# Block 2's gate rows: broadcast by TensorE from a scaled identity, in place of a round trip through DRAM

## The edit

The DRAM scratch, its store and loads, the transpose of `gac` and `grow` are removed. In their place VectorE multiplies the identity by each gate column (`diag`, eight 128x128 blocks), and TensorE multiplies a matrix of ones by it, which gives every partition the gate row; VectorE copies two banks of 512 columns to `gg`. This is done after `to_features`, for the mixer and for the feed-forward, once for each side, with five or two clock-keeping matmuls ahead of it on TensorE. GpSimd's first feed-forward product now waits for the last of these copies.

```diff
@@ -138,7 +138,6 @@
         mrow = sb("mrow", [P, 512])
         modg = sb("modg", [P, 2, 2, 8])
         gac = sb("gac", [P, 2, 2, 8])
-        grow = sb("grow", [32, P])
         gq1 = sb("gq1", [P, 2, ROPE])
         gmc = sb("gmc", [P, L, 2])
         gq2 = sb("gq2", [P, L, 2, HD])
...
@@ -285,7 +282,6 @@
             n = known.get(("n", kind) + key, 0)
             return (PSV if kind == "V" else PSS)[:, n % 4, :]
 
-        gate_dram = nc.dram_tensor("gate_scratch", [L, 32, P], F32, kind="Internal").ap()
         tab_dram = nc.dram_tensor("bias_scratch", [HEADS, 512], F32, kind="Internal").ap()
 
 
...
@@ -459,6 +455,7 @@
         hrn = w_at(H0 + 5504, HYW)
         ha = w_at(H0 + 5760, SEQ)
         hk = w_at(H0 + 6016, SEQ)
+        diag = w_at(T0 + 9984, KD, P)
 
         fg = view(S2, 0, 2, 512)
         fy = view(S2, 1024, 2, SEQ)
...
@@ -845,11 +842,20 @@
                 last = l == L - 1
                 nt = 2 if last else 4
                 ntok = nt * P
+                def gate_rows(which):
+                    for v in range(nt // 2):
+                        keep_clock("V", 2 if v else 5)
+                        pe.wait_ge(gate_diag, at("gate_diag", ph, which, v))
+                        for h in range(2):
+                            b = open_("V", ph, "gate", which, v, h)
+                            for k in range(4):
+                                ins = mm(b[:, k * P:(k + 1) * P], ones[:, :], diag[:, 4 * h + k, :])
+                            ins.then_inc(V_full, mark("V_full", ph, "gate", which, v, h))
+
                 to_features(ph + ("mix",), range(4), 1, MOD2[l]["start"], (3, 0, 3, 0) if l == 0 else (4, 0, 2, 3))
+                gate_rows(0)
                 have_features(ph + ("mix",), range(4), 2)
                 project_split(range(nt), [512] * nt, (ph, "q"))
-                pe.wait_ge(gate_cols, at("gate_cols", ph))
-                transposes("V", (ph, "gates"), [(gac[:, :, :, :].rearrange("p w s k -> p (w s k)"), slice(0, P))])
                 project_split(range(4), [512] * nt + [256] * (4 - nt), (ph, "kvf"))
                 for m in range(6):
                     tile_split(ntok, ph, "hy", m)
...
@@ -907,6 +913,7 @@
                 for c in range(2):
                     project_split(range(nt), [512] * nt, (ph, "out", c), tail=c == 1)
                 to_features(ph + ("ffn",), range(nt), 1, MOD2[l]["ffn"], (9, 0) if last else (9, 0, 0, 3))
+                gate_rows(1)
                 have_features(ph + ("ffn",), range(nt), 2)
                 ffn(ph, ntok, range(nt), act2)
                 modulation(1, MOD2[l]["end"])
...
@@ -953,7 +960,7 @@
                 if j == 0 and ph[0] == "b1":
                     gp.wait_ge(V_free, at("V_free", ph, "out", 1, 1))
                 if j == 0 and ph[0] == "b2":
-                    gp.wait_ge(residual_updated, at("residual_updated", ph, "mix", ntok // P - 1))
+                    gp.wait_ge(V_free, at("V_free", ph, "gate", 1, ntok // SEQ - 1, 1))
                 gp.wait_ge(V_free, at("V_free", ph, "up", j, 1))
                 gp.tensor_tensor(act[:, j, 0:ntok], cbuf(2 * j)[:, 0:ntok], cbuf(2 * j + 1)[:, 0:ntok], ALU.mult).then_inc(ffn_act, mark("ffn_act", ph, j))
 
...
@@ -1031,18 +1038,7 @@
                 ffn_products(gp, ("b1", l), SEQ, act1)
 
             for l in range(L):
-                ph = ("b2", l)
-                sides = 1 if l == L - 1 else 2
-                gp.wait_ge(V_free, at("V_free", ph, "gates"))
-                load(gate_dram[l], grow[:, :], "gate_stored", ph)
-                gp.wait_ge(gate_stored, at("gate_stored", ph))
-                for w, stage_ in enumerate(("mix", "ffn")):
-                    if w:
-                        gp.wait_ge(residual_updated, at("residual_updated", ph, "mix", 2 * sides - 1))
-                    elif l:
-                        gp.wait_ge(residual_updated, at("residual_updated", ("b2", l - 1), "ffn", 3))
-                    load(gg[:, 0:sides, :], gate_dram[l, 16 * w:16 * w + 8 * sides, :].rearrange("k p -> (k p)").rearrange("(o n) -> o n", o=1).to_broadcast([P, sides * D]), "gate_in", ph, stage_)
-                ffn_products(gp, ph, SEQ if l == L - 1 else 512, act2)
+                ffn_products(gp, ("b2", l), SEQ if l == L - 1 else 512, act2)
             gp.wait_ge(residual_updated, at("residual_updated", ("b2", L - 1), "ffn", 1))
             for t in range(NT):
                 load(out[0, t * P:(t + 1) * P, :], xs[:, t, :], "out_stored", "all")
...
@@ -1478,31 +1474,41 @@
                 for w, (pre, post) in enumerate((("g_pre_mix_2", "g_post_mix_2"), ("g_pre_ffn_2", "g_post_ffn_2"))):
                     gcols = [colp[:, COL[n] + 8 * l:COL[n] + 8 * l + 8].unsqueeze(1).to_broadcast([P, 2, 8]) for n in (pre, post)]
                     v.scalar_tensor_tensor(modg[:, w, :, :], modc[:, l, :, 24 * w + 8:24 * w + 16], 1.0, gcols[0], ALU.add, ALU.mult).then_inc(vector_step, step())
-                    ins = v.tensor_tensor(gac[:, w, :, :], modc[:, l, :, 24 * w + 16:24 * w + 24], gcols[1], ALU.mult)
-                    ins.then_inc(gate_cols, told("gate_cols", ph))
+                    v.tensor_tensor(gac[:, w, :, :], modc[:, l, :, 24 * w + 16:24 * w + 24], gcols[1], ALU.mult).then_inc(vector_step, step())
                 v.wait_ge(vector_step, steps[0])
                 v.tensor_copy(posf[:, 0:1], modg[:, 0, 0, 0:1]).then_inc(modulation_ready, told("modulation_ready", ph))
                 v.wait_ge(vector_step, steps[0])
+                def gate_rows(w):
+
+                    for s in range(nt // 2):
+                        if s:
+                            v.wait_ge(V_full, at("V_full", ph, "gate", w, s - 1, 1))
+                        for k in range(KD):
+                            ins = v.tensor_scalar(diag[:, k, :], ident[:, :], gac[:, w, s, k:k + 1], None, ALU.mult)
+                        ins.then_inc(gate_diag, told("gate_diag", ph, w, s))
+                        for h in range(2):
+                            v.wait_ge(V_full, at("V_full", ph, "gate", w, s, h))
+                            b = bank("V", ph, "gate", w, s, h)
+                            v.tensor_copy(gg[:, s, h * 512:(h + 1) * 512], b[:, :]).then_inc(V_free, told("V_free", ph, "gate", w, s, h))
+
                 def post(stage_, tiles):
 
                     for t in tiles:
                         v.wait_ge(sum_of_squares, at("sum_of_squares", ph, "post", stage_, t))
                         rms(rr[:, 4 + t:5 + t], ss[:, 4 + t:5 + t], D, SQD)
-                        v.wait_ge(gate_in, at("gate_in", ph, stage_))
                         v.scalar_tensor_tensor(mixo[:, t, :], mixo[:, t, :], rr[:, 4 + t:5 + t], gg[:, t // 2, :], ALU.mult, ALU.mult).then_inc(vector_step, step())
                         v.wait_ge(vector_step, steps[0])
                         v.tensor_tensor(xs[:, t, :], xs[:, t, :], mixo[:, t, :], ALU.add).then_inc(residual_updated, told("residual_updated", ph, stage_, t))
 
                 to_features(ph + ("mix",), range(4), lambda k, t: modg[:, 0, t // 2, k:k + 1],
                             lambda k, t: modc[:, l, t // 2, k:k + 1], (1, MOD2[l]["start"]))
+                gate_rows(0)
                 splits_to(first_piece[ph, "q"] + 3)
                 for t in range(0, nt, 2):
                     v.wait_ge(V_full, at("V_full", ph, "q", t))
                     b = bank("V", ph, "q", t)
                     v.tensor_copy(bqk[:, t, 0:8, :].rearrange("p (j g) d -> p g j d", g=2),
                                        b[:, :].rearrange("p (g j d) -> p g j d", g=2, d=HD)).then_inc(V_free, told("V_free", ph, "q", t))
-                v.wait_ge(V_full, at("V_full", ph, "gates"))
-                v.tensor_copy(grow[:, :], bank("V", ph, "gates")[0:32, 0:P]).then_inc(V_free, told("V_free", ph, "gates"))
                 splits_to(first_piece[ph, "kvf"] + 3)
                 for t in range(0, 4, 2):
                     v.wait_ge(V_full, at("V_full", ph, "kvf", t))
...
```

More of the change, by code:

```diff
@@ L219, in build @@
         gain1_in = sem("gain1_in")
-        gate_cols = sem("gate_cols")
-        gate_stored = sem("gate_stored")
-        gate_in = sem("gate_in")
+        gate_diag = sem("gate_diag")
         gqa_heads = sem("gqa_heads")
@@ L252, in build @@
                "exp_done": exp_done, "ffn_act": ffn_act, "filter_abs": filter_abs, "filter_ready":
-               filter_ready, "gain1_in": gain1_in, "gate_cols": gate_cols, "gate_stored": gate_stored, "gate_in": gate_in, "gqa_heads": gqa_heads,
+               filter_ready, "gain1_in": gain1_in, "gate_diag": gate_diag, "gqa_heads": gqa_heads,
                "head_squares": head_squares, "hyena_out": hyena_out, "hyena_prod": hyena_prod,
```

## What the kernel has to compute

```python
mod_x = (jax.nn.silu(c) @ w_mod[i] + b_mod[i])[:, None, :]
mod_c = (jax.nn.silu(c_ctx) @ w_mod[i] + b_mod[i])[None, None, :]
sh1, sc1, ga1, sh2, sc2, ga2 = jnp.split(mod_x, 6, axis=-1)
...
hx = rmsnorm_2(x, g_pre_mix[i]) * (1.0 + sc1) + sh1
...
x = x + ga1 * rmsnorm_2(mix_x, g_post_mix[i])
...
fx = rmsnorm_2(x, g_pre_ffn[i]) * (1.0 + sc2) + sh2
yx = conv_ffn_2(fx, w_up[i], w_ffn_conv[i], b_ffn_conv[i], w_down[i])
x = x + ga2 * rmsnorm_2(yx, g_post_ffn[i])
# the same for ctx with cga1 and cga2, unless the layer is the last
```

## The kernel as it stood

| | |
|---|---|
| time, median of 3 | 1887.71 us (1887.54 to 1888.54) |
| the profiled execution's own time | 1887.71 us |
| its span | 1885.9 us |
| TensorE (PE) busy | 1683.5 us, 89% |
| TensorE weight loads (PEld) busy | 1402.0 us, 74% |
| VectorE (DVE) busy | 1124.2 us, 60% |
| ScalarE (ACT) busy | 769.3 us, 41% |
| GpSimd (POOL) busy | 258.7 us, 14% |
| mean granted TensorE clock | 0.945 of full speed |

### Its profile

One profiled execution on the slowest core, in us unless ns is written; L12 is line 12 of the kernel. 1 busy time (PEld: TensorE's weight loads), 2 busy tenths in 40 slices (PEclk: granted clock), 3 DMA queues, 4 the chain that ended last, 5 costly groups with the idle time before them and its releaser, 6 DMA issues. The chain is left out here.

```text
span 1885.9 us, 25102 instructions
## 1 busy us (share of the span) xinstructions
PE 1683.5 (89%) x9680; PEld 1402.0 (74%) x9680; DVE 1124.2 (60%) x2151; ACT 769.3 (41%) x1248; POOL 258.7 (14%) x316
## 2 busy tenths in 40 slices
PE   6979899989798999889799789999999596979996
PEld 6657899876577998678557578888787384669984
DVE  5585677456857785553765755445333747577754
ACT  4444555334444454332144343333212432545542
POOL 2000011800002115200000001111630000001161
PEclk9989999999898999989989889999999798989998
DMA  7355566545449554523065433333222251136651
GB/s 220 117 178 157 161 186 190 179 153 168 142 158 271 161 161 166 192 72 91 23 213 161 127 90 104 89 99 103 83 96 89 90 144 52 46 101 183 187 186 48
DMA packets 265980, 256.37 MB, mean 136 GB/s; under 512 B 8777, under 2 KB 208717, under 8 KB 265606
## 3 DMA queue, kind: packets, MB, share of 16 engines
q1 hardware_dynamic: 262111, 244.66, 42.5%
q0 software_dynamic: 3104, 9.85, 1.6%
q10 hardware_dynamic: 647, 0.26, 0.1%
HBM read 253.64 MB, written 1.10 MB: 135 GB/s over the span
## 5 line engine op out<-in xcount | busy, mean ns | idle before, releaser
L1119 DVE TENSOR_TENSOR wL<-ring,wH 128x1024 fp32r<-128x1024 f32 (+2 forms) x364 | 452.3, 1248 | 336.5 <-ACT wH L1630 333.7
L1630 ACT ACTIVATE wH<-ring 128x1024 fp32r<-128x1024 f32 (+2 forms) x364 | 376.2, 1040 | 329.4 <-PE psv L541 317.4
L541 PE MATMUL psv<-hH,wH 128*128 128x256 f32 (+1 forms) x1504 | 473.2, 315 | 12.2 <-issue 12.2
L541 PE MATMUL psv<-hL,wH 128*128 128x256 f32 (+1 forms) x1504 | 471.2, 313 | 0.0
L541 PE MATMUL psv<-hH,wL 128*128 128x256 f32 (+1 forms) x1504 | 470.9, 313 | 0.0
L541 PEld LDWEIGHTS psv<-hH,wH 128*128 128x128 f32 x1504 | 290.0, 193 | 33.6 <-issue 17.8
L541 PEld LDWEIGHTS psv<-hH,wL 128*128 128x128 f32 x1504 | 289.9, 193 | 16.0
L541 PEld LDWEIGHTS psv<-hL,wH 128*128 128x128 f32 x1504 | 290.0, 193 | 15.7
L1719 ACT ACTIVATE scr<-psv,colp 128x256 f32<-128x256 f32 (+1 forms) x176 | 108.8, 618 | 328.5 <-PE psv L541 328.3
L541 PE MATMUL psv<-wH,hH 128*128 128x512 f32 (+2 forms) x468 | 186.0, 397 | 38.2 <-DVE wL L1119 26.5
L1227 DVE SCALAR_TENSOR_TENSOR scr<-psv,colp,scr 128x255 f32<-128x255 f32 (+1 forms) x176 | 96.5, 548 | 206.2 <-ACT scr L1719 206.0
(11 more groups left out here) (224 smaller groups left out, 1950.6 us busy)
## 6 DMA issues: line engine op xcount, KB each, us to landing
ring<-in_w_up SPq DMA_DIRECT2D x176, 512.0 KB, 5.2
ring<-in_w_mod SPq DMA_DIRECT2D x96, 512.0 KB, 4.7
ring<-in_w_down SPq DMA_DIRECT2D x88, 512.0 KB, 4.1
ring<-in_w_in SPq DMA_DIRECT2D x52, 512.0 KB, 4.7
ring<-in_w_out SPq DMA_DIRECT2D x32, 512.0 KB, 4.6
ring<-in_w_in SPq DMA_DIRECT2D x8, 384.0 KB, 4.1
ring<-in_w_in SPq DMA_DIRECT2D x8, 288.0 KB, 5.3
ring<-in_w_ukv SPq DMA_DIRECT2D x4, 512.0 KB, 4.0
```

The source lines that it names most:

```text
L541: return pe.matmul(o, a, b, start=start, stop=stop, skip_group_check=True)
L1119: v.tensor_tensor(lo, raw, hi.bitcast(F32), ALU.subtract).then_inc(piece_split, told("piece_split", p))
L1630: return ac.activation(o, i, ACT.Copy)
```

## On the chip

The kernel now needs 1.4% more time.

| | before | after |
|---|---|---|
| time, median | 1887.62 us (1887.27 to 1888.54) | 1913.66 us (1912.82 to 1914.12) |
| PE busy in the profiled execution | 1683.5 us | 1710.8 us |
| DVE busy | 1124.2 us | 1143.2 us |
| mean granted clock | 0.945 | 0.944 |
| span | 1885.9 us | 1914.0 us |

The kernel after takes 1.0137 times as long (95% interval 1.0119 to 1.0154): 26.0 us more, where +18 us was forecast. The profiled execution of after took 1916.09 us itself, 2.4 us over the median, and 3.3 us of its distance from before were already there ahead of the first place that changed; so its trace is compared piece by piece and not end to end.

The account below looks back on a forecast made before the run. VectorE was taken to set the pace at the four stage starts. Six rounds cost 23 us, less 1 for removals and 4 for clock: +18 us, 1906 us, range 1897 to 1913 us.

Parts of the forecast that it names:

- That VectorE's position sets the cost: At the four starts of mixer and feed-forward: VectorE's work between last hL and first wL moves the whole rest.
- The length of a round: Serial scalings, matmuls, last copy and handovers: 3.6 to 4.6 us less overlap, say 3.8 us; six rounds about 23 us.
- the matmuls: Eight 128x128 gate matmuls in a round on TensorE: 1.2 to 2.2 us, from four in 0.60 or 1.12 us.
- The scalings: VectorE's eight scalings of the identity in a round: about 1.4 us, from 1024 columns in 0.75 us in one instruction.
- What is given back: Removed gate transposes and narrow copies, under 1 us; clock recovered by added matmuls, 1 us a place, 4 us of 12.
- The removed trip through DRAM: Scratch stores and loads on GpSimd's queue: nobody on the path waited for them, so they return nothing.
- copies and handovers: In each round, the last copy on VectorE 0.68 us and handovers between the engines 0.3 us.

## Review

### Why the direction was right and the size was wrong

**The main cause.** Making the gate rows on chip put a serial chain of six rounds (VectorE scales the identity, TensorE multiplies, VectorE copies) between VectorE's last hL (the low parts of the features) and its first wL (the low parts of the weights), at the four starts of mixer and feed-forward. TensorE cannot start the projection before that wL. The distance from the last hL to the first matmul of the projection grew by 10.54, 10.54, 5.87 and 5.86 us, 32.8 us together. Some 7 us came back, mostly because the projections then ran at the full clock; the measured slowdown is 26.0 us (1887.62 to 1913.66 us).

**That VectorE's position sets the cost: right.** The forecast said that what VectorE does between its last hL and its first wL moves the rest of the kernel. With VectorE's scalings and two copies a round added alone to the kernel before, it took 19 us more (1905.49 against 1886.53 us) and TensorE's wait for wL grew from 3.96 to 9.01 us. With TensorE's matmuls added alone, with nothing to wait for, it took 2.8 us less (1883.69 us). The parts alone add up to 16 us, the whole change to 26.0 us: in it the two engines also wait for each other, VectorE 15.1 us for gate matmuls. So neither the 89% of TensorE nor the 27 us by which its busy time rose says where the cost is.

**The length of a round: this step failed.** It was put at 3.8 us, 23 us for six; measured were 32.8 us, 5.5 us a round (5.9 to 6.1 us for the first at each place, 4.4 us for the two that followed one). The failed term is the matmuls. Their price was taken from transposes of the same shape, four in 0.60 us at the full clock and 1.12 us at half of it, which made 1.2 to 2.2 us for a round's eight, and the sum of 3.8 us (less 1.4 for scalings, 0.68 for the copy, 0.3 for handovers) left them only 1.4 us. The trace after shows 16 matmul records for the eight, in 3.79, 3.79, 3.51 and 3.52 us in the first round at each place, ahead of which TensorE had idled 2.5 to 4.7 us, and 2.05 us in the two second rounds: 18.7 us in all, where the sum had 6 x 1.4 = 8.5. Two things make the difference. Four of the six bursts ran at half the clock (a granted 0.50 to 0.55, against 1.00 in the two second rounds). And an ordinary float32 matmul took more than a transpose of the same columns at the same clock: 1.95 to 2.05 us for eight against two times 0.60 at the full clock, 3.79 against two times 1.12 at half of it, so 1.6 to 1.7 times by these durations. The trace of before had both prices side by side (four transposes, then two clock-keeping matmuls of 256 columns, which are as many columns as four gate matmuls have):

```profile
1502.13 0.60 PE L591 MATMUL psv<-ident,scr 128*128 128x128 f32 x4
1502.57 1.03 PE L541 MATMUL psv<-colp,ident 128*128 128x256 f32 x4
```

The Trainium skill, in "FP8 and Floating Point Precision", section "TensorE Precision Notes", says that true FP32 takes four passes through the array. An estimate by that page, eight matmuls of 128 columns in four passes at 1.2 GHz, is 8 x 4 x 128 / 1200 = 3.4 us with one column a cycle, and 1.7 us at 2.4 GHz; the traces agree roughly, with 3.5 to 3.8 us at the low level and 1.95 to 2.05 us at the high one.

That the matmuls stand in series with VectorE was shown by an experiment: with half of the gate matmuls left out the kernel took 1902.87 us, 9.7 us less than the whole change beside its own before; the gate matmuls took 9.1 us less and the four distances shrank by 8.7 us.

**The scalings: a little low.** They were put at 1.4 us for eight and took 1.65 us, 1.5 us over six rounds.

**What is given back: a little low.** Forecast were 1 us for the removed transposes and copies and 4 us of clock. In the traces the stages behind the four places gave back 0.0, 3.2, 2.7 and 2.2 us, 8.0 us with the removals in it; by the medians it is 32.8 - 26.0 = 6.8 us. The granted clock at the start of the first three projections rose from 0.88, 0.89 and 0.83 to 1.00. That this is where the time comes from is shown by TensorE's matmuls added alone: nothing was removed there, and the same stages became 8.3 us shorter. At the first place the 3 us won were lost again in a later stretch of the same mixer, where the clock was 0.86 instead of 1.00. Without the clock-keeping matmuls of the rounds the projection at the first place still had the full clock from its second matmul on, so the gate matmuls alone are enough for it there.

**The removed trip through DRAM: right, it returned nothing.** Nothing on the path had waited for it: before, VectorE's wait for the gate load does not appear among what ended its idle time. No run removed the trip alone, so this rests on the trace.

**The sum again with the measured terms.** Matmuls +10.2, scalings +1.5, copies and handovers -1.7 us against the forecast make 22.8 into 32.8; less 6.8 instead of 5 that is 26.0 us. The range, up to 1913 us, left 7 us above the forecast, less than the 10.2 us of that one term.

**What stays open.** The same rounds moved into the stages, without their clock-keeping matmuls, cost 16.7 us instead of 26.0 us (1903.22 us). TensorE's own work, 6 x 1.95 = 11.7 us, agrees with the 11.5 us by which the trace's stages grew; of the other 5 us, 1.1 stand ahead of the first place and the rest was not located. Of the 19 us of VectorE's part alone the trace has 15 in the chain and 1.6 behind it. Executions of one kernel differ by some microseconds (the kernel before: 1883.36 to 1890.14 us), so remainders of this size decide nothing. Why the clock fell in the later stretch of layer 0's mixer was not tried; it also fell there with VectorE's part alone, and did not with TensorE's part alone.

### What to carry to other kernels

Work that replaces an idle trip through DRAM has to be priced at the point of the schedule where it is put: at the handover at which one engine releases another, even an engine that is 60% busy has no slack, and the same six rounds cost 9 us less in the middle of the stages (16.7 instead of 26.0 us). A ping-pong between two engines costs the sum of both parts and the handovers, at whatever clock TensorE has after waiting. Price a float32 matmul by a float32 matmul of the same kernel, not by a transpose of the same shape: two clock-keeping matmuls of 256 columns, at 1.03 us in the trace of before, put the eight gate matmuls at about 2 us at the full clock, and they took 1.95 to 2.05 us.

### What the runs showed of the hardware that was not expected

- Extra matmuls can make the kernel faster. TensorE's part alone, with clock-keeping and gate matmuls in idle time ahead of the four projections, gave 0.9985 times before (0.9975 to 0.9995): the first matmuls start 3.2 us later in sum, and the first two projections then run at a granted 1.00 instead of 0.88 and 0.89; the stages behind all four became 8.3 us shorter.
- A gap in front of a dependent burst can be paid twice. Gate matmuls that had to wait 3.00 us for the scalings took 3.79 us, at a granted 0.50; the same number issued without a wait behind the clock-keeping matmuls took 1.95 us. It is not so each time: with half of the gate matmuls left out the first ones also waited 3.12 us and ran at the full clock.
- Transposes also ran at either level, four in 1.12 us at a granted 0.50 or in 0.60 us at 1.00, so they were no fixed price. The Trainium skill, in "TensorE: Matmul & The Clock Gate", section "Part 4: PE-mode transpose", says that the full clock does not engage for transposes (its 8/8 state); here, where transposes stand between clock-keeping matmuls, the trace shows 0.60 us for four at a granted 1.00, so the measurement decides.
